# Weight-block sums moved from VectorE to GpSimd and two tiles later, with one chunk's second layer-norm statistics put off

## The chip, the cores and the metric

The kernel runs on eight cores of one Trainium2 chip. Each core computes one independent stream of 8192 rows, and the time is that of the slowest core in device microseconds. The engines have short names here: PE is TensorE, ACT is ScalarE, DVE is VectorE, POOL is GpSimd and SP is SyncE, which only issues DMA transfers. SBUF is the on-chip memory, PSUM the banks into which PE accumulates.

## What is computed

```python
z = x @ w_in + b_in                       # u (512) | a (512) | g (512)
v = a * sigmoid(g)                        # GLU
mixA = (window_mean(u, 2/4/8/16) - u) @ w_pool * pool_scale
mixB = swish(layer_norm(depthwise_conv31(v) + conv_b))
h = layer_norm(alpha * x + concat(mixA, mixB) @ w_out + b_out)
y = layer_norm(alpha * h + relu(h @ w_up)**2 @ w_down)      # D = 1024, D_FF = 4096
```

## The kernel before

**Tiles.** A core walks through 16 tiles (0 to 15) of 512 rows, four chunks of 128 rows each, and a 16-row sample that rides along with tile 0. Weights are bf16 in 21 blocks of 1 MB: 0 to 2 are w_in, 3 and 4 w_out, 5 to 12 w_up, 13 to 20 w_down. In tiles 0 and 1 they are cast from f32 (by POOL's DMAs `sb_wring<-wblk`; seven of them in tile 1) and kept in a scratch tensor `wscr` in HBM. From then on SP reloads each block for each tile into a ring of five slots (`sb_wring<-wscr`), a block as soon as the slot five blocks earlier is free. A wait in SP's program therefore holds back every later block.

**One tile on PE.** First comes a head: block 0 of the next tile's input projection (L344), the output projection of this tile (L438), block 1 of the next input projection, then the transposes of the normalised rows (L453, input `sb_rb` from ACT L924) between the matmuls of block 2. Then follows the up stage (L475, 256 matmuls), then the down stage. *W* is the start of the head, *U* the start of the up stage. The down stage has two forms. The standard one is 8 blocks and 256 matmuls (L493). The one with seven products (a Strassen step, L536) has 14 blocks and 224 matmuls. It needs seven sums of hidden activations (POOL L1754 and L1758, DVE L1354 and L1358), a DVE operation `dve_prod7` (L1364) that empties two banks before product 6 may start, and sums of w_down blocks. In the middle of a down stage, PE also does the sums for the convolution's layer norm (L417, L419), which wait for DVE's L1193 and L1200. `seven(t)` gives the form: seven products from tile `W0` on, except in the last tile.

**Sums of weight blocks.** Eight blocks of 1 MB are written to `wscr` once, four in each of the tiles in `WSUM`. Before, these are tiles 1 and 2: SP loads the sources into buffers that are idle then (`sb_tmp`, `sb_acc`, `sb_mix`, `sb_lnb`), DVE subtracts (L1315 to L1331, operations of 128x2048 bf16), and SP writes the results back (`sp_wsum_in`, `sp_wsum_out`, `sp_wsum_in2`, `sp_wsum_out2`) between its reloads.

**Order of the other engines.** Each engine's program is written out by hand.
- DVE, in the head: finishes the last columns of the previous tile, its second layer norm's statistics (L1393, L1398, L1400) for chunks 0 to 3, `nmean2` (L1406), two GLU products (L1075), the first layer norm's sums and statistics (L1239, L1245, L1252) and `nmean1` (L1258) chunk by chunk. In the up and down stages: 124 convolution taps (L1093, L1097, L1106), two of whose inputs are one SBUF row block and one PSUM bank, then in the down stage the work on products and hidden sums.
- POOL: `rstd2`, y(0) to y(3) (L1736, L1738 and an output DMA: the affine part of the second layer norm of the previous tile), four pooling windows, h (L1723, L1727, L1730, four chunks), the hidden sums k = 3 (L1754) and k = 1 (L1758), x1 (L1703, four chunks: the next tile's residual).
- ACT: normalises y (L931), the chunks of h (L924), then squares the relu (L900, L910) 32 times in the up stage.

Of the kernel before, what the change touches and what calls it, by code (L numbers as in the profile page):

```python
# [125 lines left out]
def emit(n_ptiles, known):  # L126
# [30 lines left out]
    with stack:  # L157
# [93 lines left out]
        s_tl = {k: ev("w_sums_in_" + k, 16) for k in ("R0", "R1", "M", "L")}  # L251
        s_ts = {k: ev("w_sums_out_" + k, 16) for k in ("R0", "R1", "M", "L")}
# [1055 lines left out]

        def dve_wsum_a(t):

            for n in range(2):
                sl = slice(n * 2048, n * 2048 + 2048)
                dve.wait_ge(s_tl[f"R{n}"], t)
                dve.wait_ge(s_tl["M"], (t, 0))
                dve.e.tensor_tensor(out=wsM[:, sl], in0=wsR[n], in1=wsM[:, sl], op=ALU.subtract).then_inc(s_tc.h, s_tc.tick((t, 1, n)))  # L1315
            for n in range(2):
                sl = slice(n * 2048, n * 2048 + 2048)
                dve.wait_ge(s_tl["L"], t)
                dve.wait_ge(s_tc, (t, 1, n))
                dve.e.tensor_tensor(out=wsR[n], in0=wsL[:, sl], in1=wsR[n], op=ALU.subtract).then_inc(s_tc.h, s_tc.tick((t, 3, n)))  # L1320
            for n in range(2):
                sl = slice(n * 2048, n * 2048 + 2048)
                dve.wait_ge(s_tc, (t, 3, n))
                dve.e.tensor_tensor(out=wsL[:, sl], in0=wsL[:, sl], in1=wsM[:, sl], op=ALU.subtract).then_inc(s_tc.h, s_tc.tick((t, 2, n)))

        def dve_wsum_b(t):
            for n in range(2):
                sl = slice(n * 2048, n * 2048 + 2048)
                dve.wait_ge(s_tl["M"], (t, 1))
                dve.wait_ge(s_tc, (t, 2, n))  # L1330
                dve.e.tensor_tensor(out=wsM[:, sl], in0=wsM[:, sl], in1=wsL[:, sl], op=ALU.subtract).then_inc(s_tc.h, s_tc.tick((t, 4, n)))  # L1331
# [811 lines left out]
```

## Time and profile before

| what | value |
|---|---|
| runs shown | 2525.7, 2590.87 and 2870.58 us, median 2590.87 us |
| profiled execution | 2521.87 us, span of its slowest core 2520.8 us |
| cores of the profiled execution | 2511.2 to 2520.8 us, granted clock 0.974 to 0.979 |
| busy share of the span | PE 95%, DVE 84%, POOL 64%, ACT 46% |
| tile 0 (with the sample and most casts) | 275.5 us |
| tile 1 (standard, casts, sums) | 194.4 us |
| tile 2 (seven products, sums) | 168.2 us |
| tiles 3, 4, 5 (seven products) | 145.2, 146.7, 144.9 us |
| tiles 6 to 14 (seven products) | 144.5 us each on average |
| tile 15 (standard, no next tile) | 145.4 us |

A tile's time is counted from its W to the next tile's W. All rows below are of core 3, the slowest.

### The profile page before, as it was taken

What the parts mean: (1) busy time and instruction counts of PE and PEld (TensorE: products, weight loads), DVE (VectorE), ACT (ScalarE), POOL (GpSimd) and SP (SyncE); (2) the same over time, 40 slices, a digit from 0 to 9 for tenths busy, and PEclk for the clock granted to TensorE, in tenths of its full rate; (3) what the DMA queues carried; (4) which work ended last, traced back from release to release, by engine and by line L of the source; (5) the groups of instructions that cost most, each with busy time, mean ns of one, the idle gap of its engine ahead of it and who ended that gap; (6) DMA issues with size and microseconds to landing.
All of it is one profiled execution on the core that took longest, in us unless ns stands there. A gap on an engine that the chain in (4) does not pass through costs nothing.

```text
span 2520.8 us, 40868 instructions; the slowest of 8 cores (2511.2 to 2520.8 us)
## 1 busy us (share of the span) xinstructions
PE 2386.9 (95%) x11724; PEld 1105.0 (44%) x11724; DVE 2116.6 (84%) x3439; ACT 1157.7 (46%) x1768; POOL 1614.4 (64%) x1136
## 2 busy tenths in 40 slices
PE   8899986997999999999999999999999999999898
PEld 3345432442444444444444444444444444444363
DVE  5877776889898989989898999989898998989813
ACT  3552451460553626354462635355373635446270
POOL 5763283293693957678494867759495766949560
PEclk9999987998999999999999999999999999999999
DMA  9889499597677677766677776667767676665652
GB/s 177 185 153 207 165 231 265 194 274 257 202 238 238 201 267 219 252 200 240 227 225 257 224 270 212 242 213 232 247 217 268 218 248 201 240 231 200 243 176 102
DMA packets 92939, 558.25 MB, mean 221 GB/s; under 512 B 12433, under 2 KB 14737, under 8 KB 34353
## 3 DMA queue, kind: packets, MB, share of 16 engines
q1 hardware_dynamic: 75490, 478.99, 55.9%
q0 software_dynamic: 17232, 76.65, 14.7%
q8 instruction: 101, 1.65, 0.3%
q14 instruction: 116, 0.95, 0.1%
HBM read 536.51 MB, written 64.21 MB: 238 GB/s over the span
## 4 chain that ended last, share of the span: by engine, by line
PE 68%; DVE 13%; issue 7%; DMA 6%; POOL 3%; ACT 2%; DVEq 0%; SPq 0%; ACTq 0%; POOLq 0%
PE bank L475 30%; PE bank L536 20%; PE bank L344 7%; PE bank L493 4%; DMA sb_tmp<-wscr 4%; DVE sb_xrt L1239 3%; PE bank L438 2%; DMA wscr<-sb_tmp 2%; DVE sb_stat L1245 2%; DVE sb_stat L1393 1%; DVE sb_vext L1075 1%; PE bank L453 1%; DVE sb_stat L1258 1%; PE bank L575 1%; POOL sb_xrt L1769 1%
## 5 line engine op out<-in xcount | busy, mean ns | idle before, releaser
L1097 DVE SCALAR_TENSOR_TENSOR bank<-sb_vext,sb_params,bank 128x512 f32<-128x512 f32 x1740 | 1152.9, 751 | 0.0
L475 PE MATMUL bank<-sb_hT,sb_wring 128*128 128x512 bf16 x3904 | 850.2, 380 | 11.8 <-DMA sb_wring<-wscr 10.8
L475 PEld LDWEIGHTS bank<-sb_hT,sb_wring 128*128 128x128 bf16 x3904 | 382.4, 98 | 474.5 <-issue 18.1
L536 PE MATMUL bank<-sb_wring,sb_rb 128*128 128x512 bf16 x2496 | 552.2, 382 | 20.4 <-DVE sb_xrt L1364 8.0
L900 ACT ACTIVATE sb_rtmp<-bank 128x512 f32<-128x512 f32 (+1 forms) x525 | 308.0, 587 | 219.9 <-PE bank L475 216.1
L536 PEld LDWEIGHTS bank<-sb_wring,sb_rb 128*128 128x128 bf16 x2496 | 245.7, 98 | 320.7 <-issue 30.9
L910 ACT ACTIVATE sb_rb<-sb_rtmp 128x512 bf16<-128x512 f32 (+1 forms) x524 | 326.0, 622 | 49.6 <-ACT sb_rtmp L900 1.9
L344 PE MATMUL bank<-sb_xT,sb_wring 128*128 128x512 bf16 x1440 | 336.6, 390 | 0.0
L1765 POOL TENSOR_TENSOR sb_xrt<-sb_xrt,sb_hT 128x512 f32<-128x512 f32 x26 | 33.0, 1269 | 339.6 <-DVE sb_hT L1377 339.6
L790 ACT ACTIVATE sb_tmp<-sb_acc 128x512 f32<-128x512 f32 x64 | 38.3, 624 | 440.3 <-DVE sb_acc L1106 380.8
L438 PE MATMUL bank<-sb_wring,sb_mix 128*128 128x512 bf16 x1024 | 226.7, 382 | 0.5 <-ACT sb_mix L858 0.3
L344 PEld LDWEIGHTS bank<-sb_xT,sb_wring 128*128 128x128 bf16 x1440 | 142.6, 100 | 167.6 <-issue 15.2
L1703 POOL TENSOR_TENSOR sb_xrt<-sb_xrt,sb_row 128x1024 f32<-128x1024 f32 x64 | 149.0, 2363 | 45.5 <-DMA sb_xrt<-xp 45.4
L1727 POOL TENSOR_TENSOR sb_xrt<-sb_xrt,sb_row 128x1024 f32<-128x1024 f32 x64 | 152.6, 2384 | 9.6 <-POOL sb_xrt L1723 0.2
L493 PE MATMUL bank<-sb_wring,sb_rb 128*128 128x512 bf16 x608 | 137.9, 388 | 22.0 <-DMA sb_wring<-wscr 22.0
L1730 POOL TENSOR_TENSOR sb_xrt<-sb_xrt,sb_row 128x1024 f32<-128x1024 f32 x64 | 151.7, 2371 | 9.8 <-POOL sb_xrt L1727 1.1
L1736 POOL TENSOR_TENSOR sb_xrt<-sb_xrt,sb_row 128x1024 f32<-128x1024 f32 x60 | 141.7, 2362 | 21.4 <-ACT sb_xrt L931 20.8
L1738 POOL TENSOR_TENSOR sb_xrt<-sb_xrt,sb_row 128x1024 f32<-128x1024 f32 x60 | 149.3, 2488 | 8.6
L438 PEld LDWEIGHTS bank<-sb_wring,sb_mix 128*128 128x128 bf16 x1024 | 100.7, 99 | 122.9 <-issue 4.6
L924 ACT ACTIVATE sb_rb<-sb_xrt,sb_stat 128x1024 bf16<-128x1024 f32 x60 | 74.5, 1243 | 171.4 <-DVE sb_stat L1258 171.4
L1715 POOL TENSOR_TENSOR sb_stat<-sb_stat,sb_mhalf 128x1 f32<-128x1 f32 (+1 forms) x65 | 37.0, 574 | 168.6 <-DVE sb_stat L1400 168.6
L1709 POOL TENSOR_TENSOR sb_stat<-sb_stat,sb_mhalf 128x1 f32<-128x1 f32 (+1 forms) x65 | 35.7, 550 | 156.6 <-DVE sb_stat L1252 155.5
(190 smaller groups left out, 2785.3 us busy)
## 6 DMA issues: line engine op xcount, KB each, us to landing
sb_wring<-wscr SPq DMA_DIRECT2D x383, 1024.0 KB, 6.4
sb_xrt<-xp SPq DMA_DIRECT2D x64, 512.0 KB, 11.8
yp<-sb_xrt POOLq DMA_DIRECT2D x60, 512.0 KB, 3.7
sb_wring<-wblk POOLq DMA_DIRECT2D x21, 1024.0 KB, 17.9
wscr<-sb_wring SPq DMA_DIRECT2D x18, 1024.0 KB, 14.9
sb_xT<-xpt POOLq DMA_DIRECT2D x15, 1024.0 KB, 16.0
sb_xrt<-wblk POOLq DMA_DIRECT2D x4, 1024.0 KB, 15.6
sb_tmp<-wscr SPq DMA_DIRECT2D x4, 1024.0 KB, 21.3
```

Of the source, the lines that this page charges most:

```text
L344: mm = pe.e.matmul(o[:, 0:T], w[:, k, j * 128:(j + 1) * 128], x[:, k, 0:T], start=k == 0, stop=k == 7)
L438: mm = pe.e.matmul(o[0:n, :], MIX(t)[:, k, c * 128:c * 128 + n], w[:, k, :], start=k == 0, stop=k == 7)
L475: mm = pe.e.matmul(out, w[:, k, i * 128:(i + 1) * 128], HT(t)[:, k, 0:T], start=k == 0, stop=k == 7)
L493: mm = pe.e.matmul(o[0:n, :], rb[:, m, c * 128:(c + 1) * 128], w[:, k, :], start=qd == 0 and k == 0, stop=qd == 3 and k == 7)
L536: mm = pe.e.matmul(o[:], a, w[:, k, :], start=frees is not None and q + k == 0, stop=q == 1 and k == 7, skip_group_check=frees is None)
L900: act.e.activation(out=r[:, 0:n], in_=BK.of[("up",) + key][:, 0:n], func=AF.Relu).then_inc(s_relu.h, s_relu.tick(key))
L910: act.e.activation(out=out, in_=r[:, 0:n], func=AF.Square).then_inc(s_rb.h, s_rb.tick(rt_of[k]))
L1097: dve.e.scalar_tensor_tensor(out=o[:], in0=src, scalar=wk, in1=o[:], op0=ALU.mult, op1=ALU.add).then_inc(s_tap.h, s_tap.tick((t, c, k)))
L1703: pool.e.tensor_tensor(out=x[0:n, :], in0=x[0:n, :], in1=rows[4][0:n, :], op=ALU.add).then_inc(s_x1.h, s_x1.tick((t, c)))
L1727: pool.e.tensor_tensor(out=x[0:n, :], in0=x[0:n, :], in1=rows[0][0:n, :], op=ALU.mult).then_inc(s_h.h, s_h.tick((t, c, 1)))
L1730: pool.e.tensor_tensor(out=x[0:n, :], in0=x[0:n, :], in1=rows[1][0:n, :], op=ALU.add).then_inc(s_h.h, s_h.tick((t, c)))
L1738: pool.e.tensor_tensor(out=x[0:n, :], in0=x[0:n, :], in1=rows[3][0:n, :], op=ALU.add).then_inc(s_y.h, s_y.tick((t, c)))
```

## The change

Sums of weight blocks go to POOL, in tiles 2 and 3. Tiles 2 and 3 get the standard down stage; seven products run in tiles 4 to 14. The new `pool_wsum` stands after h and before x1: two halves of four subtractions of 128x2048 bf16, each result written back by a DMA that POOL issues. SP loads the sources at two points (after the 9th and the 13th of the tile's later reloads). Buffers of the second half are `sb_hT`, `sb_lnb` and `sb_ptmp`, so ACT, DVE and POOL wait for the write-back before they use those again.

For tiles i = 5 to 14 (`POST(i)`) the second statistics of chunk 3 of tile i-1 move on DVE from the head to behind the last transposed copy at the start of the up stage, its normalisation on ACT behind the square of number 6 of the up stage, and on POOL `rstd2` of chunk 3 behind y(2) and y(3) behind the second pooling window. `nmean2` of chunk 2 moves between the two GLU products. In these tiles the loads of x are issued by SP at steps 5, 6, 7 and 10 instead of 4 to 7. `nmean1` and `nmean2` become `tensor_scalar` instructions (one input and a scalar column) in place of `scalar_tensor_tensor` (two inputs).

```diff
-W0 = 2
-WSUM = {1: 0, 2: 1}
+W0 = 4
+WSUM = {2: 0, 3: 1}
...
+        HOMES = (("M0", "R0", "R1", "M1"), ("H0", "L", "H1", "P"))
+        WSRC, WDST = (13, 17, 19, 15), (21, 25, 27, 23)
...
+        POSTC = (3,)
+        POST_ACT = {6: 3}
+        X_AT = (5, 6, 7, 10)
+        POST = lambda i: 0 < i < last and wino(i - 1)
...
         def dve_nmean1(t, c):
             n, s = ROWS(t), stat1[SC(t, c)]
             dve.wait_ge(s_rs1, (t, c))
-            dve.e.scalar_tensor_tensor(out=s[0:n, 16:17], in0=s[0:n, 12:13], scalar=-1.0, in1=s[0:n, 15:16], op0=ALU.mult,
-                                       op1=ALU.mult).then_inc(s_m1.h, s_m1.tick((t, c)))
+            dve.e.tensor_scalar(out=s[0:n, 16:17], in0=s[0:n, 12:13], scalar1=s[0:n, 15:16], scalar2=-1.0, op0=ALU.mult,
+                                op1=ALU.mult).then_inc(s_m1.h, s_m1.tick((t, c)))
...
+        def pool_wsum(t, n):
+
+            a, b, c, d = (home[k] for k in HOMES[n])
+            steps = ((a, b, a, (0, 1)), (b, c, b, (2,)), (c, c, a, ()), (d, d, c, (3,)))
+            for m, (o, x, y, needs) in enumerate(steps):
+                for j in needs:
+                    pool.wait_ge(s_tl[HOMES[n][j]], t)
+                if m >= 2:
+                    pool.wait_ge(s_tc, (t, n, (0, 2)[m - 2]))
+                pool.e.tensor_tensor(out=o, in0=x, in1=y, op=ALU.subtract).then_inc(s_tc.h, s_tc.tick((t, n, m)))
+                if m:
+                    pool_wsum_out(t, n, m - 1)
+            pool_wsum_out(t, n, 3)
...
                 if nx:
                     for g in range(4):
                         pool_window(nx, g)
+                        if g - 1 in range(len(post)):
+                            pool_y(i - 1, post[g - 1])
...
+                if i in WSUM:
+                    pool_wsum(i, 0)
+                    pool_wsum(i, 1)
...
+                    if i in WSUM and k in (8, 12):
+                        sp_wsum_in(i, k // 12)
+                    if nx and wino(i - 1) and k in X_AT:
+                        sp_x(nx, X_AT.index(k))
+                    elif nx and not wino(i - 1) and 4 <= k < 8:
                         sp_x(nx, k - 4)
```

On POOL, at the start of a tile from 5 on, the program before has y of chunks 2 and 3 (multiply, add, output DMA each) in a row ahead of the pooling windows, which begin with the last row here (`sb_ptmp<-sb_uext`):

```order
L1736 TENSOR_TENSOR sb_xrt<-sb_xrt,sb_row 128x1024
L1738 TENSOR_TENSOR sb_xrt<-sb_xrt,sb_row 128x1024
L1741 DMA yp<-sb_xrt 128x1024
L1736 TENSOR_TENSOR sb_xrt<-sb_xrt,sb_row 128x1024
L1738 TENSOR_TENSOR sb_xrt<-sb_xrt,sb_row 128x1024
L1741 DMA yp<-sb_xrt 128x1024
L1598 DMA sb_xT<-xpt 128x4096
L1678 TENSOR_TENSOR sb_ptmp<-sb_uext 128x526
```

At the same place the changed program (its lines have other numbers) has after y(2) the `rstd2` of chunk 3, two windows and only then y(3):

```order
L1759 DMA yp<-sb_xrt 128x1024
L1733 TENSOR_TENSOR sb_stat<-sb_stat,sb_mhalf 128x1
L1614 DMA sb_xT<-xpt 128x4096
L1696 TENSOR_TENSOR sb_ptmp<-sb_uext 128x526
L1707 TENSOR_SCALAR sb_ptmp<-sb_ptmp 128x512
L1714 TENSOR_TENSOR sb_mix<-sb_ptmp,sb_uext 128x512
L1696 TENSOR_TENSOR sb_ptmp<-sb_uext 128x526
L1696 TENSOR_TENSOR sb_ptmp<-sb_ptmp 128x524
L1707 TENSOR_SCALAR sb_ptmp<-sb_ptmp 128x512
L1714 TENSOR_TENSOR sb_mix<-sb_ptmp,sb_uext 128x512
L1754 TENSOR_TENSOR sb_xrt<-sb_xrt,sb_row 128x1024
L1756 TENSOR_TENSOR sb_xrt<-sb_xrt,sb_row 128x1024
```

What moved is y(3), with the wait for its normalised input, behind two windows and ahead of everything else that POOL does in the tile.

On DVE, at the start of the up stage of a tile from 5 on, the changed program has the two statistics of chunk 3 and their variance between the last copies of transposed rows (`sb_hT<-bank`) and the taps, and its `nmean2` ten taps later:

```order
L1321 TENSOR_SCALAR sb_hT<-bank,sb_params 128x512 x2
L1394 BN_STATS sb_stat<-sb_xrt 128x6 x2
L1399 BN_AGGR sb_stat<-sb_stat 128x2
L1401 TENSOR_SCALAR sb_stat<-sb_stat 128x1
L1121 SCALAR_TENSOR_TENSOR bank<-sb_vext,sb_params,bank 128x512 x10
L1407 TENSOR_SCALAR sb_stat<-sb_stat 128x1
```

Before, the same five instructions stood in the head, ahead of the GLU products:

```order
L1393 BN_STATS sb_stat<-sb_xrt 128x6 x2
L1398 BN_AGGR sb_stat<-sb_stat 128x2
L1400 TENSOR_SCALAR sb_stat<-sb_stat 128x1
L1406 SCALAR_TENSOR_TENSOR sb_stat<-sb_stat 128x1 x4
L1075 SCALAR_TENSOR_TENSOR sb_vext<-sb_tmp 128x512 x2
```

What moved is chunk 3's share of the second statistics, from the head to the up stage; the `nmean2` of the other chunks stay in the head as `TENSOR_SCALAR`.

On POOL, in tiles 2 and 3, the changed program has the sums between the last chunk of h and x1 (the last of these rows):

```order
L1748 TENSOR_TENSOR sb_xrt<-sb_xrt,sb_row 128x1024
L1785 TENSOR_TENSOR sb_tmp<-sb_acc,sb_tmp 128x2048
L1785 TENSOR_TENSOR sb_acc<-sb_mix,sb_acc 128x2048
L1793 DMA wscr<-sb_tmp 128x2048
L1785 TENSOR_TENSOR sb_mix<-sb_mix,sb_tmp 128x2048
L1793 DMA wscr<-sb_acc 128x2048
...
L1785 TENSOR_TENSOR sb_ptmp<-sb_ptmp,sb_hT 128x2x1024
L1793 DMA wscr<-sb_hT 128x2048
L1793 DMA wscr<-sb_ptmp 128x2x1024
L1721 TENSOR_TENSOR sb_xrt<-sb_xrt,sb_row 128x1024 x4
```

x1 there stood directly behind h before, or, in a tile with seven products, behind the hidden sums.

## Rows read from the trace of the kernel before

**Rows 1.** Windows by tile: busy us of five engines, clock, DMA share, GB/s.

```profile
275.50:469.90 194.40, 157.40 (x730) 70.66 (x727) 138.41 (x215) 70.17 (x105) 92.24 (x65) 0.89 0.84 222
469.90:638.10 168.20, 147.74 (x675) 66.10 (x674) 145.16 (x220) 70.56 (x105) 103.40 (x64) 0.93 0.79 247
...
1074.90:2375.40 1300.50, 1274.11 (x6067) 585.41 (x6066) 1188.96 (x1936) 634.62 (x944) 912.30 (x603) 0.99 0.68 233
2375.40:2520.80 145.40, 129.01 (x705) 68.20 (x703) 47.14 (x95) 54.94 (x104) 57.58 (x39) 0.96 0.38 135
```

**Rows 2.** Windows of one stage each, same columns.

```profile
679.30:783.30 104.00, 104.00 (x484) 47.15 (x483) 99.66 (x155) 50.95 (x81) 74.39 (x48) 1.00 0.83 254
220.20:275.50 55.30, 55.30 (x484) 28.51 (x482) 33.65 (x57) 8.91 (x12) 11.48 (x8) 1.00 0.81 210
469.90:506.40 36.50, 36.47 (x193) 17.49 (x192) 28.16 (x58) 19.46 (x24) 19.95 (x16) 1.00 0.50 173
1221.20:1260.60 39.40, 36.59 (x193) 17.48 (x192) 31.50 (x61) 19.58 (x24) 25.29 (x20) 1.00 0.48 173
```

**Rows 3.** Waits of PE in tile 1: line and releaser, total us, times, longest.

```profile
PE bank L493 <- DMA sb_wring<-wscr: 22.0, 2, 14.4
PE bank L475 <- DMA sb_wring<-wscr: 10.8, 1, 10.8
```

**Rows 4.** The SP queue in tile 1: packets, MB, share of 16 engines.

```profile
q1 hardware_dynamic: 5040, 32.51, 52.0%
```

**Rows 5.** Waits of PE in tiles 6 to 14.

```profile
PE bank L453 <- ACT sb_rb L924: 26.4, 18, 3.2
```

**Rows 6.** Timeline of DVE, start of tile 7: start, us, line [idle before].

```profile
1227.46 1.29 DVE L1393 BATCH_NORM_STATS2 sb_stat<-sb_xrt 128x6 f32<-128x512 f32 x2
...
1230.11 0.16 DVE L1406 SCALAR_TENSOR_TENSOR sb_stat<-sb_stat 128x1 f32<-128x1 f32 x1 [0.45 <-POOL sb_stat L1715]
1230.35 3.46 DVE L1075 SCALAR_TENSOR_TENSOR sb_vext<-sb_tmp 128x512 f32<-128x512 f32 x2
...
1248.55 2.23 DVE L1258 SCALAR_TENSOR_TENSOR sb_stat<-sb_stat 128x1 f32<-128x1 f32 x1 [0.68 <-POOL sb_stat L1709]
```

**Rows 7.** Timeline of POOL, tile 7: start, us, line [idle before].

```profile
1260.84 2.37 POOL L1736 TENSOR_TENSOR sb_xrt<-sb_xrt,sb_row 128x1024 f32<-128x1024 f32 x1
...
1287.97 1.20 POOL L1723 TENSOR_SCALAR sb_xrt<-sb_xrt,sb_stat 128x1024 f32<-128x1024 f32 x1
...
1312.71 4.22 POOL L1754 TENSOR_TENSOR sb_mix<-sb_rb 128x1024 bf16<-128x1024 bf16 x2
...
1329.37 9.32 POOL L1703 TENSOR_TENSOR sb_xrt<-sb_xrt,sb_row 128x1024 f32<-128x1024 f32 x4
```

**Rows 8.** Timeline of ACT, tile 7, seventh square of the up stage.

```profile
1273.67 0.63 ACT L910 ACTIVATE sb_rb<-sb_rtmp 128x512 bf16<-128x512 f32 x1
```

**Rows 9.** Timeline of DVE, tile 7, around the hidden sums.

```profile
1336.88 0.69 DVE L1345 TENSOR_TENSOR sb_xrt<-bank,sb_xrt 128x512 f32<-128x512 f32 x1 [1.03 <-PE bank L536]
1337.48 3.57 DVE L1354 TENSOR_TENSOR sb_rb<-sb_rb 128x1024 bf16<-128x1024 bf16 x4
...
1347.99 1.28 DVE L1364 SCALAR_TENSOR_TENSOR sb_xrt<-bank,sb_xrt 128x512 f32<-128x512 f32 x2
```

**Rows 10.** Timeline of PE, tile 7: products 5 and 6 and half of 7.

```profile
1343.51 10.52 PE L536 MATMUL bank<-sb_wring,sb_rb 128*128 128x512 bf16 x48
```

**Rows 11.** Timeline of POOL and of DVE, tile 2, both reading SBUF.

```profile
563.95 6.16 POOL L1754 TENSOR_TENSOR sb_mix<-sb_rb 128x1024 bf16<-128x1024 bf16 x2
...
563.19 4.93 DVE L1331 TENSOR_TENSOR sb_tmp<-sb_tmp,sb_lnb 128x2048 bf16<-128x2048 bf16 x2 [1.82 <-DMA sb_tmp<-wscr]
```

**Rows 12.** Two DVE lines over the run: count, shortest/median/longest ns.

```profile
L1331 DVE TENSOR_TENSOR sb_tmp<-sb_tmp,sb_lnb x4: 1219/1552/3132, 402.1 to 565.0; 128x2048 bf16<-128x2048 bf16 x4
...
L1093 DVE TENSOR_SCALAR bank<-sb_vext,sb_params x60: 792/803/814, 139.5 to 2308.7; 128x512 f32<-128x512 f32 x60
```

**Rows 13.** Timeline of DVE, tile 1: sums for the convolution statistics.

```profile
455.47 0.69 DVE L1193 TENSOR_TENSOR sb_lnb<-sb_acc 128x512 f32<-128x512 f32 x1
```

More of the change, by code:

```diff
@@ L174, in emit @@
         mix = sb("mix", [128, 8, TT], BF16)
-        ptmp = [sb(f"ptmp{i}", [128, PH + TT]) for i in range(2)]
+        ptmpb = sb("ptmp", [128, 2, PH + TT])
+        ptmp = [ptmpb[:, i, :] for i in range(2)]
         fixb = sb("fixb", [128, 16])
@@ L250, in emit @@
         s_dg, s_pa = ev("diag"), ev("tap_sum")
[L251 to L252 removed]
+        s_tl = {k: ev("w_sums_in_" + k, 16) for k in HOMES[0] + HOMES[1]}
+        s_ts = {k: ev("w_sums_out_" + k, 16) for k in HOMES[0] + HOMES[1]}
         s_tc = ev("w_sums")
@@ L835, in act_mean_sq @@
                 act.wait_ge(s_lnA, ln_before(t))
+            if not smp(t) and t - 1 in WSUM:
+                act.wait_ge(s_ts["L"], t - 1)
             act.wait_ge(s_st, t)
@@ L876, in act_hT @@
             T = TW(t)
+            if not smp(t) and t - 1 in WSUM:
+                act.wait_ge(s_ts["H0"], t - 1)
+                act.wait_ge(s_ts["H1"], t - 1)
             if before(t) is not None and wino(t - 1):
@@ L992, in act_program @@
                     for c in range(4):
-                        act_ynorm(i - 1, c)
+                        if not (POST(i) and c in POSTC):
+                            act_ynorm(i - 1, c)
                 if i == last:
@@ L1019, in act_program @@
                         act_hT("s", 2)
+                    if POST(i) and mc in POST_ACT:
+                        act_ynorm(i - 1, POST_ACT[mc])
                     if mc == (31 if i in WSUM else 26):
@@ L1289, in dve_hT @@
             T = TW(t)
+            if not smp(t) and t - 1 in WSUM:
+                dve.wait_ge(s_ts["H0"], t - 1)
+                dve.wait_ge(s_ts["H1"], t - 1)
             if before(t) is not None and wino(t - 1):
@@ L1307, in dve_y1 @@
                                 op=ALU.add).then_inc(s_y1.h, s_y1.tick((t, h, c)))
[L1309 to L1331, printed above, removed]
         def dve_first_cols(t, r):
@@ L1405, in dve_nmean2 @@
             dve.wait_ge(s_rs2, (t, c))
-            dve.e.scalar_tensor_tensor(out=s[0:n, 16:17], in0=s[0:n, 12:13], scalar=-1.0, in1=s[0:n, 15:16], op0=ALU.mult,
-                                       op1=ALU.mult).then_inc(s_m2.h, s_m2.tick((t, c)))
+            dve.e.tensor_scalar(out=s[0:n, 16:17], in0=s[0:n, 12:13], scalar1=s[0:n, 15:16], scalar2=-1.0, op0=ALU.mult,
+                                op1=ALU.mult).then_inc(s_m2.h, s_m2.tick((t, c)))
         def dve_program():
@@ L1437, in dve_program @@
                 taps = dve_taps(nx) if nx else iter(())
-                if i > 0 and wino(i - 1):
+                if POST(i):
+                    for r in range(2):
+                        dve_last_cols(i - 1, r)
+                        dve_bn2(i - 1, 1, r)
+                        dve_var2(i - 1, r)
+                    for c in (2, 3):
+                        if c not in POSTC:
+                            dve_bn2(i - 1, 0, c)
+                            dve_bn2(i - 1, 1, c)
+                            dve_var2(i - 1, c)
+                    dve_nmean2(i - 1, 0)
+                    dve_nmean2(i - 1, 1)
+                elif i > 0 and wino(i - 1):
                     for r in range(2):
@@ L1460, in dve_program @@
                     dve_glu(nx, 0)
+                    if POST(i) and 2 not in POSTC:
+                        dve_nmean2(i - 1, 2)
                     dve_glu(nx, 1)
@@ L1486, in dve_program @@
                     dve_nmean2("s", 0)
+                if POST(i):
+                    for c in POSTC:
+                        dve_bn2(i - 1, 0, c)
+                        dve_bn2(i - 1, 1, c)
+                        dve_var2(i - 1, c)
                 step(taps, 10)
+                if POST(i):
+                    for c in POSTC:
+                        dve_nmean2(i - 1, c)
                 if i == 0:
@@ L1490, in dve_program @@
                     dve_hT("s", 3)
-                if i in WSUM:
-                    step(taps, 20)
-                    dve_wsum_a(i)
-                    step(taps, 22)
-                    dve_wsum_b(i)
-                    step(taps, 52)
-                else:
-                    step(taps, 94)
+                step(taps, 94)
                 if wino(i):
@@ L1811, in pool_program @@
                     continue
+                post = POSTC if POST(i) else ()
                 for c in range(4):
-                    pool_rstd2(i - 1, c)
+                    if c not in post:
+                        pool_rstd2(i - 1, c)
                 pool_y(i - 1, 0)
@@ L1823, in pool_program @@
                     pool_rstd2("s", 0)
-                pool_y(i - 1, 2)
-                pool_y(i - 1, 3)
+                if 2 not in post:
+                    pool_y(i - 1, 2)
+                for c in post:
+                    pool_rstd2(i - 1, c)
+                if 3 not in post:
+                    pool_y(i - 1, 3)
                 if i + 2 <= last and wino(i):
```

85 lines of the change are left out of this document (31 added, 54 removed).

## The prediction

> **What bounds the kernel now.** I read the windows by tile first: the reader is to see TensorE busy nearly throughout, 1274.1 of 1300.5 us in tiles 6 to 14, and two tiles that stand out, tile 1 with 194.4 us and tile 2 with 168.2 us [rows 1]. The stages by themselves say what a tile costs when nothing waits. A head behind a standard tile takes 36.5 us, a standard down stage 55.3 us (an up stage has as many matmuls and takes as long), and up and down with seven products 104.0 us [rows 2]. A standard tile without waits is thus 36.5 + 111.0 (two times 55.3 and 0.4 for the statistics) = 147.5 us, and one with seven products 140.5 us. Tiles 6 to 14 take 1300.5 / 9 = 144.5 us, so each loses 4.0 us, and since up and down are at their 104.0, it loses them in the head. The waits of TensorE name the place: 26.4 us in nine heads, at the transposes L453, for ACT's L924, the normalised rows of h [rows 5]. The rest, 1.1 us a tile, is half clock that is granted behind some of these gaps. In tile 7 the head is 39.4 us with 36.6 us of busy TensorE [rows 2]. In tile 1 the waits are for weight blocks: 22.0 + 10.8 = 32.8 us [rows 3], with a granted clock of 0.89.
>
> **Tile 1.** The change takes 8 MB of transfers of sums out of it and SP's waits for DVE among its reloads. The hardware queue moved 32.51 MB in 52.0% of 194.4 us, 3.1 us of all 16 engines per MB [rows 4], so the sums were about 25 us of the DMA engines; less than the 32.8 us of waits, the rest being SP's waits. The seven casts stay. TensorE was busy for 157.4 us where 147.5 is a standard tile: 10 us of half clock and of the sample's work, of which I take back 4. 194.4 - 32.8 - 4 = 157.6 us. Bounds: 150 (half clock gone too) and 194.4 (the casts alone make the waits, a rival below).
>
> **Tiles 2 and 3.** They become standard tiles of 147.5 us, if the sums on POOL stay out of the way. The trace has no 128x2048 bf16 subtraction on POOL. Below it is bounded by two of POOL's 128x1024 bf16 ones, 2 x 2.11 = 4.2 us [rows 7]; above by the same beside VectorE's, 6.2 us [rows 11]. I take 4.2: VectorE does taps then, with one SBUF input, which did not slow POOL. With issues and waits of the DMAs (0.6 + 0.6 us, seven times on the path of the two halves) the eight subtractions are about 40 us. In tile 7, h runs from U + 27.3 (1287.97 - 1260.63) to U + 52.1 [rows 7]. The sums then end at U + 92 and x1 (9.3 us) at U + 101. VectorE's sums for the convolution statistics, six operations with two SBUF inputs, begin 14.4 us ahead of a standard tile's end [rows 13], at U + 96, in the middle of x1. Both engines then wait for each other. Rows 11 show how: two subtractions on VectorE took 4.93 us, where a lone one takes 1.22 [rows 12], and two on POOL 6.16 where they take 4.22: each operation waits for one of the other engine. Two or three of x1's operations are still to come, 5 to 7 us, some 2 of them slack. I count 5 us of wait and 1.8 of half clock behind it: 154.3 us a tile (147.5 and 157 as bounds). What is behind the waiting VectorE there, its statistics and the last columns, is wanted by TensorE directly.
>
> **Tile 4** follows a standard tile and has seven products: 36.5 + 104.0 = 140.5 us.
>
> **Heads of tiles 5 to 14.** Removed from VectorE's chain in the head are chunk 3's two statistics with the variance, from 1227.46 to 1229.27 or 1.8 us, and the wait of 0.45 us for its `rstd2` [rows 6]. The last `nmean1` took 2.23 us where such an instruction takes 0.16 [rows 6]: two SBUF inputs beside POOL's y. As `tensor_scalar` it has one; the taps' `tensor_scalar` L1093, from SBUF with scalar columns, took 792 to 814 ns in 60 cases beside any work of POOL [rows 12], so I price it at 0.16 and gain 2.07. Together 4.3 us, more than the 2.9 us gap. The head is then 36.5 us: 4.0 us less a tile.
>
> The Trainium skill speaks against one step: its page "SBUF — State Buffer", section "Who interferes with whom", says that `tensor_scalar` can enter a two-port mode and then contends with GpSimd like an operation with two SBUF inputs. By the page nmean1 would keep its 2 us; by rows 12 it would not.
>
> **What these tiles pay.** VectorE's 1.95 us of chunk 3 stand at the start of the up stage now; its waits in the down stage, such as the 1.03 us ahead of L1345 [rows 9], take most of it, and its hidden sums begin some 0.5 us later, at U + 77.4 (in tile 7: 1337.48 or U + 76.9). On POOL, y(3) has to wait for its normalisation behind square number 6, which ends at 1274.30 or U + 13.7 [rows 8]; with two times its 0.63 us for twice the columns that is U + 14.9. POOL comes to it some 4 us earlier and idles. Then follow y(3) (two operations of 2.37 us and the issue of its DMA, 6.0 us), the longer two of the windows that end at 1287.97 (12.5 us), and h of 24.7 us (1287.97 to 1312.71): h ends at about U + 58.3 instead of U + 52.1, and x1 moves from U + 68.7 to 78.1 [rows 7] to U + 74.9 to 84.2. Before, only its last operation met VectorE's hidden sums: L1354 took 3.57 us for four, of which the first waited 1.1 [rows 9]. Now three of four are in the way. With alternation as in rows 11 VectorE's first sum waits for the second operation of x1 to end (2.2 us), the second and third sums for one each (2.36): 6.9 us in all. `dve_prod7` (L1364) stood at 1349.27 - 1260.63 = U + 88.6 at its end [rows 9], and TensorE wants it 6.9 us behind 1343.51, at U + 89.8 [rows 10]. Since the first wait of 1.1 is in that time already, it comes 5.8 + 0.5 us later, at U + 94.9: TensorE waits 5.1 us in front of product 6, and about 0.9 more is half clock. The tile is 140.5 + 6.0 = 146.5 us, 2.0 more than now. The gap has moved from the head to the down stage.
>
> **Tile 15** keeps its order and gains a quick `nmean1`: 145.4 [rows 1] - 2.0 = 143.4 us.
>
> **The sum.** Tile 0 is as before, 275.5. 275.5 + 157.6 + 2 x 154.3 + 140.5 + 10 x 146.5 + 143.4 = 2490.6 us, against a span of 2520.8 in this execution. Its own time is 2521.87; with that 1.1 us I say 2491. That execution lies near the lowest of the three runs (2525.7); their median of 2590.87 is 2.7% above it and is not explained by any wait in this trace, so the sum goes by the profiled execution.
>
> **The rivals.**
> - *VectorE is held up only once.* If after the first wait VectorE keeps its turn, as it does between its eight hidden sums when POOL is idle, the delay is 2.2 + 0.5 = 2.7 us, of which 1.1 is in rows 9 already and 1.2 is slack: 0.3 to 0.4 of wait remain. Ten tiles of 140.8, and tiles 2 and 3 of 149: 2491 - 57 - 11 = 2423 us. For it speaks that POOL's x1 has no more than four operations; against it rows 11.
> - *`nmean1` still waits for POOL.* Then 2.07 of the 4.3 us stay, the head's chain is late by about 0.7 us, with clock 1.5, and the time 2491 + 15 = 2506 us. Rows 12 speak against it. This is what the page named above would make of it.
> - *Tile 1 keeps its waits: slower than before.* If the casts, not the sums, fill the DMA queues there, reloads behind their casts come as late as now, and tile 1 stays at 194.4: 2491 + 36.8 = 2528 us. It decides from 30 us of waits left in tile 1 on. For it: two of the waits are L493's, for blocks that are cast in this very tile [rows 3]. Against it: 25 of some 160 us of DMA time go.
> - *The waits of tiles 5 to 14 are smaller, not none*: POOL's y(3) starts earlier or the slack is larger; each us is 10 us of the total, 2460 to 2480.
>
> **How the numbers follow.** About 2% of 2522, some 50 us, is what a measurement of this kernel can tell from no change: under 2471 is faster, over 2572 slower. Alternation with the full price, 2480 to 2505: 0.45, forecast 2491. A smaller wait, 2455 to 2480: 0.13, two thirds of it faster. VectorE held up once, 2410 to 2440: 0.27. `nmean1` waiting: 0.05. Tile 1 unchanged: 0.07, and 0.03 for more than I see, over 2572. The range of 8 in 10 is 2413 to 2515; the forecast's own is 2475 to 2510. Faster: 0.27 + 0.09 = 0.36 and 0.02 of combinations; slower 0.03; the same 0.59.
>
> **What would show it.** In the windows by tile: tile 1 near 158, tiles 2 and 3 near 154, tile 4 at 140.5, tiles 5 to 14 at 146.5 with a head of 36.5. Waits of TensorE at L453 gone, and one of about 5 us a tile at the product matmuls for `dve_prod7`. On VectorE `nmean1` at 0.16 us, the first three of eight hidden sums at over 2 us. On POOL, h ending near U + 58. The prediction is wrong if the hidden sums run through in 5 to 8 us, or if tile 1 shows more than 20 us of waits.

## The result and the profile after

| what | before | after |
|---|---|---|
| ratio to the kernel before | 1 | 0.989 (95% interval 0.9857 to 0.9922) |
| median of the runs | 2558.28 us (4 runs) | 2497.11 us (4 runs, 2487.63 to 2509.81) |
| profiled span, slowest core | 2520.8 us (core 3) | 2500.0 us (core 5) |

The medians lie further apart than the ratio says because some executions of the kernel before were disturbed; the ratio leaves those out. The change is worth 1.1%: the interval lies clear of 1, but the gain is smaller than the 2% that the prediction wants for "faster". The sum of the prediction was 2490.6 us against a span of 2500.0.

The windows by tile of the kernel after (columns as in [rows 1]) are those of tiles 1, 2, 3, of tiles 6 to 14 together and of tile 15:

```profile
core 5: us, PE busy (x) PEld busy (x) DVE busy (x) ACT busy (x) POOL busy (x), PEclk, DMA share, GB/s
276.10:434.50 158.40, 149.75 (x729) 69.08 (x726) 123.39 (x207) 70.12 (x105) 86.65 (x65) 1.00 0.87 214
434.50:591.10 156.60, 149.44 (x707) 68.08 (x706) 128.92 (x207) 69.14 (x103) 114.86 (x72) 0.98 0.79 235
591.10:748.00 156.90, 149.74 (x708) 68.18 (x707) 128.02 (x204) 69.09 (x103) 114.14 (x71) 0.98 0.79 228
748.00:888.30 140.30, 140.30 (x675) 64.57 (x674) 126.13 (x208) 70.24 (x105) 95.60 (x63) 1.00 0.72 238
1034.80:2355.40 1320.60, 1282.34 (x6067) 585.19 (x6066) 1211.84 (x1936) 630.15 (x944) 923.66 (x603) 0.98 0.67 229
2355.40:2500.00 144.60, 128.63 (x705) 68.14 (x703) 45.32 (x95) 54.70 (x104) 57.58 (x39) 0.97 0.38 135
```

Beside [rows 1], tile 1 fell from 194.4 to 158.4 us, while tiles 6 to 14 rose from 144.5 to 1320.6 / 9 = 146.7 us each. Tiles 2 and 3 are standard tiles now, at 156.6 and 156.9 us where 147.5 was the price without waits. This is core 5, the slowest. On the eight cores of this execution four of the 16 such tiles take 156.6 us or more, two of them here; the other twelve take 147.3. The two largest waits of TensorE in tiles 1 to 3 on core 5 (total us, times, longest):

```profile
PE bank L432 <- DVE sb_lnb L1215: 14.3, 2, 7.1
PE bank L508 <- DMA sb_wring<-wscr: 5.9, 2, 3.3
```

The 32.8 us of [rows 3] are down to 5.9 at the down stage (L508 was L493). The 14.3 us at L432, the statistics matmul that was L417, are one wait of 7.1 us in each of tiles 2 and 3. From tile 4 to 14 one single kind of wait is left:

```profile
PE bank L551 <- DVE sb_xrt L1365: 42.5, 10, 4.4
```

Ten waits of 4.2 to 4.4 us, one in each of tiles 5 to 14, for `dve_prod7` (L1365, before L1364). Behind the wait 16 matmuls take 5.30 us, where 16 take 3.62 elsewhere in the tile; the granted clock between 1307.5 and 1316.0 is 0.81:

```profile
1311.69 5.30 PE L551 MATMUL bank<-sb_wring,sb_rb 128*128 128x512 bf16 x16 [4.21 <-DVE sb_xrt L1365]
```

The waits at the transposes of [rows 5] are gone, and the head of tile 7 (same columns as [rows 2]) takes 36.3 us, all of it busy:

```profile
1181.20:1217.50 36.30, 36.30 (x193) 17.43 (x192) 26.66 (x58) 18.28 (x23) 24.34 (x19) 1.00 0.51 186
```

Where the ten waits come from is seen on POOL and DVE in tile 7, whose up stage starts at U = 1217.53. First POOL's timeline (start, us, line, idle before):

```profile
1232.47 2.37 POOL L1754 TENSOR_TENSOR sb_xrt<-sb_xrt,sb_row 128x1024 f32<-128x1024 f32 x1 [5.60 <-ACT sb_xrt L952]
...
1251.24 1.19 POOL L1741 TENSOR_SCALAR sb_xrt<-sb_xrt,sb_stat 128x1024 f32<-128x1024 f32 x1
...
1292.63 10.64 POOL L1721 TENSOR_TENSOR sb_xrt<-sb_xrt,sb_row 128x1024 f32<-128x1024 f32 x4
```

POOL idles 5.60 us for the late normalisation of chunk 3 in front of y(3); h starts at U + 33.7 instead of U + 27.3 [rows 7], and x1 at U + 75.1. DVE's timeline of the same stretch:

```profile
1294.76 9.06 DVE L1355 TENSOR_TENSOR sb_rb<-sb_rb 128x1024 bf16<-128x1024 bf16 x4
1303.74 2.48 DVE L1359 TENSOR_TENSOR sb_rb<-sb_rb 128x1024 bf16<-128x1024 bf16 x4
...
1310.76 1.27 DVE L1365 SCALAR_TENSOR_TENSOR sb_xrt<-bank,sb_xrt 128x512 f32<-128x512 f32 x2
```

The first four hidden sums take 9.06 us where they took 3.57 [rows 9], x1's four operations 10.64 instead of 9.32. One by one, the four sums take 0.79, 2.83, 2.84 and 2.83 us: the first gets in ahead of x1's second operation, each of the others waits for one operation of x1, as in [rows 11]. `dve_prod7` ends at 1312.03 or U + 94.5; the prediction had U + 94.9.

In tile 2 (U = 470.8) the wait has another origin. ACT's timeline has the four squares that DVE's sums for the convolution statistics need:

```profile
568.27 2.19 ACT L806 ACTIVATE sb_tmp<-sb_acc 128x512 f32<-128x512 f32 x4 [40.64 <-DMA wscr<-sb_tmp]
```

They stood 40.64 us in wait for the write-back of `sb_tmp`, the first buffers of the weight sums, which are also the squares' place. DVE and POOL at that time:

```profile
565.51 0.69 DVE L1215 TENSOR_TENSOR sb_lnb<-sb_acc 128x512 f32<-128x512 f32 x1
569.52 6.77 DVE L1222 TENSOR_TENSOR sb_tmp<-sb_tmp 128x512 f32<-128x512 f32 x1 [3.33 <-ACT sb_tmp L806]
576.22 0.68 DVE L1215 TENSOR_TENSOR sb_lnb<-sb_lnb,sb_acc 128x512 f32<-128x512 f32 x1
```

```profile
566.48 9.26 POOL L1721 TENSOR_TENSOR sb_xrt<-sb_xrt,sb_row 128x1024 f32<-128x1024 f32 x4
```

DVE could do its first sum at 565.51. The second had to wait 3.33 us for the squares, arrived while x1 was running, and took 6.77 us, to half a microsecond behind the end of x1 at 575.74.

On core 0 the write-back of tile 2 (U = 465.77) landed in time, at U + 88.5. There all six of DVE's sums take 0.68 to 0.69 us each, from 560.49 to 564.18, and it is x1 that stands. Its first operation takes 4.83 us instead of 2.37, until the sums are through:

```profile
561.56 11.78 POOL L1721 TENSOR_TENSOR sb_xrt<-sb_xrt,sb_row 128x1024 f32<-128x1024 f32 x4
```

### The profile page after: what moved, and what is told of

It is laid out like the page before. It is cut to its first block, busy times and chain, and to the rows that moved or that the text cites. A ratio compares the mean times of both kernels' runs of the same rounds, so it can differ in the third digit from the quotient of the medians.

```text
span 2500.0 us, 40859 instructions; the slowest of 8 cores (2476.4 to 2500.0 us)
## 1 busy us (share of the span) xinstructions
PE 2393.3 (96%) x11788; PEld 1106.3 (44%) x11788; DVE 2101.2 (84%) x3399; ACT 1148.6 (46%) x1764; POOL 1640.2 (66%) x1144
## 3 DMA queue, kind: packets, MB, share of 16 engines
q0 software_dynamic: 19536, 85.04, 16.1%
## 4 chain that ended last, share of the span: by engine, by line
PE 44%; issue 31%; DVE 12%; POOL 6%; DMA 5%; ACT 1%; DVEq 0%; POOLq 0%; ACTq 0%; SPq 0%
PE bank L359 12%; PE bank L551 8%; PE bank L453 8%; DVE bank L1121 7%; PE bank L490 6%; PE bank L508 6%; DMA wscr<-sb_tmp 2%; DMA sb_wring<-wblk 2%; PE bank L468 1%; PE bank L590 1%; DMA sb_wring<-wscr 1%; POOL sb_ptmp L1696 1%; PE bank L398 1%; DVE sb_rb L1359 1%; POOL sb_xrt L1745 1%
## 5 line engine op out<-in xcount | busy, mean ns | idle before, releaser
L551 PE MATMUL bank<-sb_wring,sb_rb 128*128 128x512 bf16 x2112 | 482.3, 390 | 42.5 <-DVE sb_xrt L1365 42.5
L551 PEld LDWEIGHTS bank<-sb_wring,sb_rb 128*128 128x128 bf16 x2112 | 210.7, 100 | 308.7 <-issue 73.0
L359 PE MATMUL bank<-sb_xT,sb_wring 128*128 128x512 bf16 x1440 | 326.4, 382 | 0.0
L508 PE MATMUL bank<-sb_wring,sb_rb 128*128 128x512 bf16 x1120 | 247.6, 382 | 5.9 <-DMA sb_wring<-wscr 5.9
L1800 POOL TENSOR_TENSOR sb_xrt<-sb_xrt,sb_hT 128x512 f32<-128x512 f32 x22 | 28.0, 1271 | 244.9 <-DVE sb_hT L1378 244.9
L508 PEld LDWEIGHTS bank<-sb_wring,sb_rb 128*128 128x128 bf16 x1120 | 110.0, 99 | 139.5 <-issue 11.6
L1733 POOL TENSOR_TENSOR sb_stat<-sb_stat,sb_mhalf 128x1 f32<-128x1 f32 (+1 forms) x65 | 37.2, 577 | 183.7 <-DVE sb_stat L1401 183.4
L1331 DVE TENSOR_TENSOR sb_xrt<-bank,sb_xrt 128x512 f32<-128x512 f32 x40 | 27.5, 688 | 135.9 <-PE bank L508 124.0
```

What stands on the lines that cost most here:

```text
L359: mm = pe.e.matmul(o[:, 0:T], w[:, k, j * 128:(j + 1) * 128], x[:, k, 0:T], start=k == 0, stop=k == 7)
L508: mm = pe.e.matmul(o[0:n, :], rb[:, m, c * 128:(c + 1) * 128], w[:, k, :], start=qd == 0 and k == 0, stop=qd == 3 and k == 7)
L551: mm = pe.e.matmul(o[:], a, w[:, k, :], start=frees is not None and q + k == 0, stop=q == 1 and k == 7, skip_group_check=frees is None)
```

## The experiments

All are edits of the kernel after, except the last. U is the start of a tile's up stage.

**e1: chunk 3's second statistics back in the head.** The rest of the change stays.

```diff
-        POST = lambda i: 0 < i < last and wino(i - 1)
+        POST = lambda i: False
```

> The changed kernel with chunk 3's second statistics, normalisation and y(3) back in the head for all tiles (POST off); sums on GpSimd and tensor_scalar for nmean stay. Theory 1 (y(3) waits for its late normalisation, GpSimd's x1 moves into VectorE's hidden sums, VectorE and GpSimd alternate): x1 is back at U + 69 to 78, the wait of 4.2 us a tile for dve_prod7 in tiles 5 to 14 goes, and the head keeps only what tensor_scalar did not remove, 2.6 - 2.07 = 0.6 us; tiles of about 141.5 instead of 146.5 us, span about 2450. Rival A (putting off the statistics is what removed the head's gap, tensor_scalar little): tiles of 143.5 to 144.5, span 2470 to 2480.

Measured: 0.9688 of the kernel before (0.966 to 0.9715), span 2438.4 us. Tiles 5 to 14 take 1409.5 / 10 = 141.0 us. The waits of TensorE there:

```profile
PE bank L468 <- ACT sb_rb L945: 4.8, 10, 0.7
```

The wait for `dve_prod7` is gone and some 0.5 us a tile is left in the head. Rival A falls: `tensor_scalar` alone nearly closes the head's gap. The postponement costs 5.7 us a tile.

**e2: only the move of the weight sums.** POST off as in e1, and `nmean1` and `nmean2` as `scalar_tensor_tensor` again. The later steps of SP's loads of x stay in e1 and e2.

```diff
-            dve.e.tensor_scalar(out=s[0:n, 16:17], in0=s[0:n, 12:13], scalar1=s[0:n, 15:16], scalar2=-1.0, op0=ALU.mult,
-                                op1=ALU.mult).then_inc(s_m1.h, s_m1.tick((t, c)))
+            dve.e.scalar_tensor_tensor(out=s[0:n, 16:17], in0=s[0:n, 12:13], scalar=-1.0, in1=s[0:n, 15:16], op0=ALU.mult,
+                                       op1=ALU.mult).then_inc(s_m1.h, s_m1.tick((t, c)))
```

> The changed kernel with POST off and nmean1 and nmean2 as scalar_tensor_tensor again: only the move of the weight sums (GpSimd, tiles 2 and 3, seven products from tile 4) is left. If the parts are independent, tiles 1 to 4 stay at 158, 157, 157, 140 us (42 us less than in the kernel before) and tiles 5 to 14 are at 144.5 us again with the 2.6 us wait at the transposes: span 2521 - 42 = about 2479. Against e1 this gives the price of scalar_tensor_tensor: 2 to 3 us a tile if it waits for GpSimd, nothing if not.

Measured: 0.9858 (0.9828 to 0.9888), span 2493.3 us. The transposes wait again in tiles 5 to 14:

```profile
PE bank L468 <- ACT sb_rb L945: 30.5, 19, 2.9
```

Tiles 5 to 14 take 1460.5 / 10 = 146.05 us on this core, 1.5 more than expected, and tiles 2 and 3 were late on it (156.9 and 157.0). So the move of the sums, with those loads, brings 1.4%, the other form of `nmean` 1.7% on top of it (e1), and the postponement takes about as much away again (0.989).

**e3: y(3) behind the fourth pooling window instead of the second.** Nothing else is changed.

```diff
-                        if g - 1 in range(len(post)):
-                            pool_y(i - 1, post[g - 1])
+                        if g - 3 in range(len(post)):
+                            pool_y(i - 1, post[g - 3])
```

> The changed kernel with y(3) behind the fourth pooling window instead of the second, so GpSimd does not idle 5.6 us for the normalisation; VectorE's work stays as changed. Theory 1: x1 ends 5.6 us earlier, U + 80; only its last operation or two meets the hidden sums, dve_prod7 is late by 1 us at most, tiles 5 to 14 are 140.5 to 141.5 us, span 2440 to 2450. Rival B (the wait for dve_prod7 comes from the 1.95 us of statistics that VectorE now does in the up stage): nothing changes, 146.5 us a tile, span 2500.

Measured: 0.9618 (0.9597 to 0.964), span 2428.8 us. The windows of tile 2, tile 3 and tiles 5 to 14:

```profile
436.10:592.50 156.40, 149.25 (x708) 67.98 (x707) 131.08 (x207) 69.29 (x103) 114.68 (x72) 0.98 0.76 229
592.50:739.70 147.20, 147.20 (x707) 67.71 (x706) 121.14 (x197) 67.95 (x101) 115.88 (x70) 1.00 0.76 243
880.10:2283.60 1403.50, 1403.50 (x6741) 645.90 (x6740) 1296.28 (x2151) 701.71 (x1049) 1012.56 (x670) 1.00 0.71 240
```

Tiles 5 to 14 take 140.35 us each with no wait of TensorE left, although DVE still does chunk 3's statistics in the up stage. Rival B falls. The hidden sums in one of these tiles (U = 1197.1):

```profile
1274.33 4.09 DVE L1355 TENSOR_TENSOR sb_rb<-sb_rb 128x1024 bf16<-128x1024 bf16 x4
1278.34 2.48 DVE L1359 TENSOR_TENSOR sb_rb<-sb_rb 128x1024 bf16<-128x1024 bf16 x4
...
1285.36 1.28 DVE L1365 SCALAR_TENSOR_TENSOR sb_xrt<-bank,sb_xrt 128x512 f32<-128x512 f32 x2
```

Four sums in 4.09 us, and `dve_prod7` at U + 89.5, just in time. By the way the rows show that tile 3 has lost its wait (147.2 us) and tile 2 not (156.4), with x1 at U + 95.7 in both.

**e4: x1 waits for the hidden sums.** Here POOL is later still than in the kernel after, but out of DVE's way.

```diff
                 if nx:
+                    if POST(i):
+                        pool.wait_ge(s_s4, (i, 3))
                     for c in range(4):
                         pool_x1(nx, c)
```

> The changed kernel with one wait added: in tiles 5 to 14 GpSimd starts x1 only when VectorE's eight hidden sums are done. Theory 1: the hidden sums take 0.6 us each, dve_prod7 ends at about U + 88 and TensorE's wait for it goes; x1 then runs from U + 82 to 92 or later and meets the six sums for the convolution statistics (U + 88 on), two or three alternations of 2.1 us, so a wait of 2 to 4 us at the statistics matmuls instead: tiles of 143 to 146 us, span 2465 to 2495. Rival C (GpSimd's lateness as such, not the meeting of the two engines, delays TensorE): no better than 146.5 us a tile, 2500 or more.

Measured: 0.9714 (0.9676 to 0.9752), tiles 5 to 14 at 142.1 us. DVE in one of them:

```profile
1274.75 2.49 DVE L1355 TENSOR_TENSOR sb_rb<-sb_rb 128x1024 bf16<-128x1024 bf16 x4
1277.16 2.50 DVE L1359 TENSOR_TENSOR sb_rb<-sb_rb 128x1024 bf16<-128x1024 bf16 x4
...
1285.37 2.03 DVE L1215 TENSOR_TENSOR sb_lnb<-sb_acc 128x512 f32<-128x512 f32 x1
1287.33 2.83 DVE L1222 TENSOR_TENSOR sb_tmp<-sb_tmp 128x512 f32<-128x512 f32 x1
```

Both groups of hidden sums take 2.5 us, as when DVE is alone, and `dve_prod7` is no longer waited for. x1 now meets the sums for the convolution statistics, of which two take 2.03 and 2.83 us instead of 0.68. TensorE's ten waits for them are short:

```profile
PE bank L432 <- DVE sb_lnb L1215: 11.8, 10, 1.2
```

That is 1.2 us a tile, less than the 2 to 4 expected, since only two sums were hit. Rival C falls: POOL's lateness as such costs nothing, the meeting of the two engines does.

**e5: x1 of tiles 2 and 3 behind the sums for the statistics.**

```diff
                 if nx:
+                    if i in WSUM:
+                        pool.wait_ge(s_cb, (nx, 2))
+                        pool.wait_ge(s_qb, (nx, 2))
                     for c in range(4):
                         pool_x1(nx, c)
```

> The changed kernel with one wait added: in tiles 2 and 3 GpSimd starts x1 only when VectorE's six sums for the convolution statistics are done. In the changed kernel ACT's squares for these sums waited until U + 97.5 for the write-back of sb_tmp, and the second sum was then shut out until x1 had ended, U + 105.5. Theory D (the late write-back makes the sums late, x1 makes them later still): the sums run from about U + 98.5 to 102, TensorE waits some 2 us instead of 7.1, tiles 2 and 3 at 150 to 151 us, tiles 5 to 14 unchanged. Theory E (x1 alone): sums end at U + 98.4, no wait, tiles of 147.3 us. Rival F (write-back alone, x1 does not matter): still 156.7 us.

Measured: 2507.01 us in the profiled execution, without a ratio; tile 15 alone takes 167 us on six of its cores, against 145.4 before, so it is read by tiles. On eight cores, 15 of the 16 tiles 2 and 3 take 147.3 to 147.5 us, and TensorE waits at the statistics in none. The write-back landed earlier than in the tiles of core 5 above; in three tiles it was late by the border found under e7, at U + 94.1, 94.4 and 95.3, and the six sums still took 0.68 to 0.69 us each. So rival F falls: without x1 in the way a delay of this size does not reach the statistics. Later landings, up to U + 98.4 in the other runs, did not occur here. The 16th tile, of 148.7 us, follows the landing at U + 95.3: x1 starts at U + 100.1 there, and TensorE waits 1.25 us at the transposes of the next head. That the late x1 makes this wait is not shown. Theories D and E are not told apart by this run.

**e7: the first half of the weight sums 12 us earlier,** between chunks 1 and 2 of h. x1 stays where it was.

```diff
                 for c in range(4):
                     pool_h(i, c)
+                    if i in WSUM and c == 1:
+                        pool_wsum(i, 0)
...
                 if i in WSUM:
-                    pool_wsum(i, 0)
                     pool_wsum(i, 1)
```

> The changed kernel with the first half of the weight sums of tiles 2 and 3 between chunks 1 and 2 of h, 12 us earlier, so that sb_tmp is written back at about U + 85; x1 stays where it is. Theory D: ACT's squares come with the convolution's results, the six sums start at U + 94.7, one us ahead of x1, and whoever runs first goes on: VectorE, so tiles of 147.3 us (157 if GpSimd comes first). Theory E: x1 overlaps the sums as before, 156.7 us. Tiles 5 to 14 unchanged at 146.5 us, span about 2480.

Measured: 2505.37 us in the profiled execution, without a ratio and again with 167 us for tile 15 on two cores. The write-back of `sb_tmp` lands between U + 76.7 and U + 83.6 on all cores, x1 starts at U + 95.7 to 95.9 and so where it did, and none of the 16 tiles waits at the statistics: all take 147.3 us. Theory E falls, theory D stands. The six runs with both in their old place (the kernel after, e1 to e4, e8) give 96 such tiles: in 15 of them the write-back landed at U + 93.87 or later, and TensorE waited 7.1 to 7.2 us in each; in the other 81 it landed at U + 93.67 or earlier, and there was no wait. The 15 tiles take 156.4 to 157.2 us, the 81 take 147.3 to 147.5. The second sum of the 15 began between U + 95.3 and U + 99.8 and always ended 0.55 to 0.56 us behind x1. In the 81 x1's first operation took 4.83 to 5.00 us and ended 2.2 us behind the last sum. So x1 in its old place costs TensorE nothing where the write-back lands in time, and a tile 9 us (7.1 of wait, the rest at a lower clock) where it is late by even a fraction of one.

**e8: e3 with the two-input form of `nmean`.** The edits are those of e2 and e3.

> y(3) behind the fourth window as in e3, and nmean1 and nmean2 with two SBUF inputs again (scalar_tensor_tensor). If such an instruction waits for GpSimd's y and tensor_scalar does not: the last nmean1 takes 2.2 us again, the head's chain of 26.7 us after W becomes 28.7 against 27.6 needed, so a wait of about 1 us at the transposes in tiles 5 to 14 and 0 to 1.7 of half clock: 141.5 to 143 us a tile, span 2440 to 2455. If put-off statistics suffice: 140.4 us as in e3, 2429.

Measured: 0.9637 (0.961 to 0.9663); tiles 5 to 14 at 140.4 us, no wait of TensorE. `nmean1` in this kernel (count, shortest, median, longest ns) and in the kernel after:

```profile
L1280 DVE SCALAR_TENSOR_TENSOR sb_stat<-sb_stat x65: 137/160/2244, 125.3 to 2326.6; 128x1 f32<-128x1 f32 x64, 16x1 f32<-16x1 f32 x1
```

```profile
L1280 DVE TENSOR_SCALAR sb_stat<-sb_stat x65: 193/214/215, 127.2 to 2383.6; 128x1 f32<-128x1 f32 x64, 16x1 f32<-16x1 f32 x1
```

The two-input form still loses up to 2.24 us to POOL, the other form never more than 0.215. In each of tiles 5 to 14 the last `nmean1` takes 2.2 us, as before. Yet the heads have no gap: postponing chunk 3 is enough by itself. In tile 7 the first `nmean1` starts at W + 16.1, where it was W + 19.4 in the kernel before. Of these 3.3 us 2.25 are the statistics and the wait that left. The rest goes with DVE reaching its GLU products ahead of POOL's y. They took 3.46 us together [rows 6]; here, in the head of tile 6, where y starts at 1044.11:

```profile
1041.96 0.69 DVE L1099 SCALAR_TENSOR_TENSOR sb_vext<-sb_tmp 128x512 f32<-128x512 f32 x1
1042.94 0.69 DVE L1099 SCALAR_TENSOR_TENSOR sb_vext<-sb_tmp 128x512 f32<-128x512 f32 x1 [0.22 <-ACT sb_tmp L765]
```

Expected was a wait of 1 us; that did not come.

**e9: y(3) later, first half earlier, x1 behind the sums.** The edits of e3, e7 and e5 together.

> The changed kernel with y(3) behind the fourth window, the first half of the weight sums 12 us earlier, and x1 of tiles 2 and 3 behind VectorE's sums. If the three waits found so far are all: tile 1 at 158, tiles 2 and 3 at 147.3, tiles 4 to 14 at 140.4, span about 2428 - 9 = 2419, 4% less than the kernel before. If x1 is now too late for the next head: a new wait in the heads of tiles 3 and 4.

Measured: 0.9565 (0.9487 to 0.9642), median 2441.4 us of four runs, the fastest 2419.07. The slowest cores, 6 and 7, took 2439.6 us, with 167.7 us for tile 15 at a granted clock of 0.80; the other six took 2409.9 to 2416.8. Core 3 in tile 1, in tiles 2 and 3, and in tiles 5 to 14:

```profile
275.50:433.10 157.60, 151.31 (x729) 69.44 (x726) 123.46 (x207) 70.23 (x105) 86.71 (x65) 0.99 0.85 221
433.10:727.70 294.60, 294.60 (x1414) 135.52 (x1413) 245.97 (x403) 138.71 (x206) 229.12 (x141) 1.00 0.76 243
868.10:2271.00 1402.90, 1402.90 (x6738) 645.59 (x6737) 1295.48 (x2150) 700.12 (x1049) 1011.83 (x670) 1.00 0.69 239
```

TensorE has no gap in tiles 2, 3 and 5 to 14: 147.3 us for a standard tile and 140.3 for one with seven products. No new wait shows in the heads of tiles 3 and 4 on any core. It beats both kernels; its interval and e3's overlap.

**e10: the kernel before with the sums on DVE, but in tiles 2 and 3.**

```diff
-W0 = 2
-WSUM = {1: 0, 2: 1}
+W0 = 4
+WSUM = {2: 0, 3: 1}
```

> The kernel before with only two numbers changed: the sums of weight blocks stay on VectorE and SP but run in tiles 2 and 3, and seven products start with tile 4. Theory G (what tile 1 gains is that the sums leave it, whoever does them): tile 1 at 158 us. In tiles 2 and 3 SP's waits for VectorE stand among the reloads again, and VectorE has 8 subtractions of 1.2 to 3.4 us more, 10 to 20 us in a tile of 147.5 in which it had about 16 us to spare: tiles of 150 to 160 us; tile 4 at 140.5, tiles 5 to 14 at 144.5 as before: span 2475 to 2500. Rival H (GpSimd is what makes it work): tiles 2 and 3 above 165 us, or tile 1 above 170, span over 2510.

Measured: 0.9912 (0.9876 to 0.9949), span 2497.8 us; tile 1 at 161.1, tiles 2 and 3 at 160.9 and 162.9 us. Its waits in tiles 2 and 3:

```profile
PE bank L493 <- DVE sb_xrt L1306: 15.8, 2, 8.1
PE bank L417 <- DVE sb_lnb L1193: 6.4, 2, 3.4
```

Tile 1 gains by the sums leaving it, whoever does them (theory G). TensorE then waits 11 us for DVE in each of tiles 2 and 3, which take 1 to 3 us more on this core than the 160 that theory G allowed (155.2 to 163.0 on all cores). With the sums on POOL these tiles are at 147.3 us where the write-back is in time. Rival H falls at 163 us, on the near side of its bound.

## Why the prediction was right or wrong

- **Tile 1**, 157.6 us: 158.4, and 154.9 to 162.0 on the other cores. The sums' traffic and SP's waits had been the cause of 27 of the 32.8 us; e10 confirms that their leaving is what counts. The rival with tile 1 unchanged is out.
- **Tile 4**, 140.5: 140.3.
- **Tiles 5 to 14**, 146.5 us: 146.7. The head lost its gap, y(3) idled POOL for 5.60 us (some 4 were said), h ended at U + 58.5 (58.3 was said; its own terms add up to 58.1), DVE and POOL alternated, and the gap came back in front of product 6. The terms were off in both directions: 4.2 us of wait where 5.1 was said, and 2.0 of half clock where 0.9 was. e3 and e4 show the place and the cause. The rival that DVE is held up only once is out for these tiles: three of four sums took 2.8 us, 6.6 us more than four undisturbed ones, where the prediction had 6.9.
- **The head's terms were counted as if both edits were needed.** The step "together 4.3 us, more than the 2.9 us gap" is true, but either edit would have done (e1 leaves 0.5 us, e8 none). What the postponement also gives, the GLU products ahead of POOL's y, was not in the sum: 2.25 us were priced, 3.3 came. Seen so, the postponement bought half a microsecond a tile and cost six.
- **The page of the Trainium skill.** "SBUF — State Buffer", "Who interferes with whom", lets `tensor_scalar` contend with GpSimd when its operands meet the conditions of a two-port mode. No run here shows that for a 128x1 column: 65 instructions, 215 ns at most. The same page of the Trainium skill, section "SBUF: two separate sides", says of a VectorE operation with two SBUF inputs and a GpSimd operation that reads SBUF that the one that starts first has the shared ports for its whole instruction and the other is blocked. The trace agrees in tile 7, with 2.83 us for a sum of 0.68. In tile 2 it does not: there a sum stood for more than one instruction, 6.77 us, and the measurement decides.
- **Tiles 2 and 3: the step that failed.** The prediction had 154.3 us: x1 from U + 92, DVE's sums from U + 96 in the middle of it, and alternation, which made 5 us of wait and 1.8 of half clock. None of the three held.
  - The order is the other way round. h ends at U + 58.9 in tile 2; the prediction took U + 52.1 from tile 7, which follows a tile with seven products. So x1 starts at U + 95.7, 1 us behind DVE's first sum at U + 94.7.
  - The engines do not alternate there. In the 81 tiles with the squares in time DVE's sums run through and x1 stands: 147.3 us, no wait. In the 15 late ones DVE stands until x1 is over: 7.1 us of wait, 156.4 to 157.2 us.
  - What decides is the landing of `sb_tmp`, and the prediction left ACT's wait for it out. On core 5 it took 20.6 us from an issue at U + 76.7 and missed the border of U + 94. The squares waited for a write-back of this buffer in the kernel before, too, 42.89 us in tile 1, but there it landed nearly 26 us before the last two squares began (454.99):

```profile
429.33 1.15 ACT L790 ACTIVATE sb_tmp<-sb_acc 128x512 f32<-128x512 f32 x2 [42.89 <-DMA wscr<-sb_tmp]
```

- **Luck in the sum.** That 156.6 and 156.9 us lie near 154.3 is luck: on five of the eight cores both tiles take 147.3, which would have made the term 14 us too high. Of the 9.4 us between 2490.6 and 2500.0 these two tiles are 4.9.
- **Tile 15**, 143.4: 144.6. Taking 2.0 us off for `nmean1` was wrong: its long wait of 7.7 us at the transposes (for `sb_xT` from ACT) is as long as before (7.6), so the last `nmean1` is not what ends it.
- **Against what: the other step that failed.** The sum was made against the profiled execution, 2491 of 2522 or 1.2% less, and 1.1% was measured. The prediction also gives the median of 2590.87, against which the same 2491 would be 3.9% less, over three times the measured change. It calls that median unexplained by any wait in the trace; so the time that it forecast says little of the change unless it is set beside 2522 alone. And the chance of 0.38 for faster by over 2% was too high for a forecast of 1.2% whose main alternative, DVE held up once, went against a row that was in hand [rows 11].

## What to carry to other kernels

Work that is taken off a critical chain must be followed through every engine on which it reappears: here 2 us of statistics, moved into spare time of VectorE, left GpSimd idle for its input, and GpSimd's later block x1, 6 us late, ran into VectorE's two-input operations. Where two engines hold each other up, as VectorE and GpSimd did here, place their blocks against each other by the time at which the later one gets there, and put an operation that waits for late input behind work that does not. A write-back is a wait for everyone who reuses the buffer: price its landing time under the load of that stretch, not its issue.
